# Own angles and tables beside the gates' last piece, and a prologue with other hands: ScalarE squares head 0's queries, GpSimd scales the keys' rotary columns

## The chip, the cores and the metric

The kernel runs on the 8 cores of one Trainium2 chip, as one program. Each core has its own five engines (TensorE for matrix products, VectorE, ScalarE, GpSimd, and SyncE, which only issues transfers), its own SBUF and its own PSUM. The cores don't talk to each other: each takes one quarter of one of the two sequences. The metric is the device time of an execution in microseconds (us), set by the slowest core; lower is better.

## The reference, cut to what matters

One layer of a bidirectional hybrid encoder: 2 sequences of 8192 tokens, width 1024. A mixer with two groups (a gated linear recurrence in both directions, and latent attention with 8 heads), a cross-attention to 256 memory tokens, and a feed-forward part. The change lies in the mixer, between the recurrence's gates and the attention's first head. This is what is computed there:

```python
def rope_tables(positions):
    inv = ROPE_THETA ** (-jnp.arange(0, QK_ROPE, 2, dtype=jnp.float32) / QK_ROPE)
    ang = positions.astype(jnp.float32)[..., None] * inv
    return jnp.cos(ang), jnp.sin(ang)

def rg_lru(x, w_a, b_a, w_i, b_i, lam, reverse):
    r = jax.nn.sigmoid((block_diag(x, w_a) + b_a).astype(jnp.float32))
    i = jax.nn.sigmoid((block_diag(x, w_i) + b_i).astype(jnp.float32))
    log_a = -LRU_C * r * jax.nn.softplus(-lam.astype(jnp.float32))
    a = jnp.exp(log_a)
    mult = jnp.sqrt(-jnp.expm1(2.0 * log_a))
    b = mult * (i * x.astype(jnp.float32))
...
def mla_attention(proj, cos, sin, q_a_norm, w_uq, kv_a_norm, w_ukv, q_norm, k_norm):
    B_, S_, _ = proj.shape
    c_q = rms_norm(proj[..., OFF_CQ:OFF_CKV], q_a_norm)
    c_kv = rms_norm(proj[..., OFF_CKV:OFF_KR], kv_a_norm)
    k_rope = proj[..., OFF_KR:IN_COLS]
    q = (c_q @ w_uq).reshape(B_, S_, MLA_HEADS, QK_HEAD)
    kv = (c_kv @ w_ukv).reshape(B_, S_, MLA_HEADS, QK_NOPE + V_DIM)
    k_nope, v = kv[..., :QK_NOPE], kv[..., QK_NOPE:]
    k_rope_h = jnp.broadcast_to(k_rope[:, :, None, :], (B_, S_, MLA_HEADS, QK_ROPE))
    k = jnp.concatenate([k_nope, k_rope_h], axis=-1)
    q = rms_norm(q, q_norm)
    k = rms_norm(k, k_norm)
    q = jnp.concatenate([q[..., :QK_NOPE], apply_rope(q[..., QK_NOPE:], cos, sin)], axis=-1)
    k = jnp.concatenate([k[..., :QK_NOPE], apply_rope(k[..., QK_NOPE:], cos, sin)], axis=-1)
...
```

A query or key has 64 plain and 32 rotary columns; the latents are 256 wide for the queries and 128 for the keys, and the keys' rotary part is shared by the heads. Full softmax attention over all 8192 keys follows.

## The kernel before

Each core owns 2048 positions and their two outer neighbours (2050 columns), and computes the keys and values of all 8192 positions of its sequence. The program is written out for each engine by hand, stage by stage. Every engine runs its list strictly in order, and waits on semaphores where it needs another's result.

**Stage A** (to 587 us in the profiled execution) makes the projections and the gates. Its loop, `for i in A_ITERS` (i from -5 to 22), is one software pipeline: window i's gates, block i+2's projection and so on. There are 22 gate windows; the last (i = 21, `NL - 1`) has 409 columns and four channel tiles. For a window ScalarE takes eight tanhs from PSUM (L1523, L1528), four Exps (L1535), a Square (L1540) and a Sqrt (L1542) over all four tiles; VectorE makes four products on the tanh results (L1914) and one on the Sqrt's (L1953). SyncE stores `a` when ScalarE has squared it (L763) and `b` when VectorE has made the last product (L767), and waits for both to land before the stage ends. ScalarE's functions lie in several tables; where the next function isn't in the loaded one, an `ACT_TABLE_LOAD` stands ahead of it, and bears the same line.

At i = 22 (`NL`) no window is left. There VectorE makes the angles of the core's own positions (`own_angles`, L2010 to L2025, nine instructions of 128x514), ScalarE takes their sines (L1592), and VectorE arranges the rotary part of the query weights (L1943, L1944) and writes the tables (`own_tables`, L2032, L2033, ten instructions). The positions were loaded by SyncE behind window 19's store (L774, L776), the query weights by GpSimd (L1041, at i = 20). The stage ends with `end_of_stage` (L742 to L744): each of the five engines drains and then waits until all have.

**The prologue** makes head 0's keys, values and queries. The list `prologue_steps` (L579 to L592), common to all engines, goes over 16 key blocks of 512 keys; in step kb stand `kv` of block kb, `kn` of block kb-1 and `kt` of block kb-2, and then one third of a query block: `q`, `qss` or `qn` by kb % 3. There are five query blocks of 410 columns; the last goes first.

- `kv`: TensorE multiplies (L1149), ScalarE squares the 64 plain key columns and copies the values (L1608, L1609), VectorE sums the squares and adds the rotary part's sum (`dve_k_sum`, L2088, L2090), GpSimd takes the root, a power of -0.5 on 128x4 (`key_root`, L879).
- `kn`: VectorE scales the plain columns from PSUM (L2094) and the 32 rotary columns from SBUF (L2095) by the root, and writes both, as bf16, to one of two tiles.
- `kt`: TensorE transposes the four tiles (L1156), ScalarE copies them to the key array (L1615).
- `kx` (every fourth block): TensorE brings the shared rotary columns of 2048 keys into rows (L1172), ScalarE copies them (L1600).
- `q`: TensorE multiplies into bank 4 (L1138); VectorE copies that to SBUF as `QAF` (`dve_q`, L2061) and squares it (L2063). `qss`: TensorE sums the squares over the partitions (L1144), ScalarE takes Ln and Exp (L1483, L1485). `qn`: VectorE scales the queries (`dve_qn`, L2070), and writes plain and turned columns (L2072 to L2077).

Ahead of the steps VectorE copies a row of sums (L2099, 2.29 us), and behind them it adds two such rows (L2123).

**Attention** follows (first matmul L1223, its Exp L1634), with the later heads' keys and queries made beside it by the same helpers `dve_q`, `dve_qn`, `dve_k_sum` and `dve_kn`, and behind it the output projections, the cross-attention and the feed-forward part. Their order is not touched by the change.

## Time and profile before

| what | value |
|---|---|
| time, three executions | 2416.27, 2417.20, 2421.78 us (median 2417.20) |
| the profiled execution | 2407.69 us |
| its span, slowest core (core 7) | 2406.0 us |
| spans of the 8 cores | 2396.0 to 2406.0 us |
| TensorE, VectorE, ScalarE, GpSimd busy | 81%, 70%, 76%, 23% of the span |
| stage A, prologue | 0 to 586.7 us, 586.7 to 642.6 us |
| granted TensorE clock, mean | 0.923 of full speed |

The profile is of one execution, on its slowest core. A share of the span is a mean over stages with different limits, so for a change in one place the rows of that place have to be read. In a row in order of time stand the start (us from the span's start), the busy time of the row (us), engine, line, operation, what is written and read with its size, the count, and in brackets how long the engine had been idle before and what ended that. PE is TensorE, DVE VectorE, ACT ScalarE, POOL GpSimd, SP SyncE; a q behind the name means the engine's queue of instructions that issue or wait.

### The profile page before, as it was taken

What the parts mean: (1) busy time and instruction counts of PE and PEld (TensorE: products, weight loads), DVE (VectorE), ACT (ScalarE), POOL (GpSimd) and SP (SyncE); (2) the same over time, 40 slices, a digit from 0 to 9 for tenths busy, and PEclk for the clock granted to TensorE, in tenths of its full rate; (3) what the DMA queues carried; (4) which work ended last, traced back from release to release, by engine and by line L of the source; (5) the groups of instructions that cost most, each with busy time, mean ns of one, the idle gap of its engine ahead of it and who ended that gap; (6) DMA issues with size and microseconds to landing.
All of it is one profiled execution on the core that took longest, in us unless ns stands there. A gap on an engine that the chain in (4) does not pass through costs nothing.

```text
span 2406.0 us, 52171 instructions; the slowest of 8 cores (2396.0 to 2406.0 us)
## 1 busy us (share of the span) xinstructions
PE 1950.2 (81%) x16917; PEld 1085.9 (45%) x16917; DVE 1694.1 (70%) x3338; ACT 1826.9 (76%) x2197; POOL 557.8 (23%) x530
## 2 busy tenths in 40 slices
PE   3667766752698888989899888898887699999997
PEld 1222222311355555555555555565443245555554
DVE  2797888887776766757575868611456499889986
ACT  3698889996699889999999999998456464444440
POOL 3444544443222211212121222200101010001100
PEclk9888888865699999999999999999999899999999
DMA  7445555626032322223233222160103043324406
GB/s 154 88 127 117 138 127 120 141 98 147 15 91 53 79 82 56 68 53 89 68 82 73 53 51 65 42 135 1 57 1 36 1 48 42 44 27 49 49 1 140
DMA packets 158468, 174.99 MB, mean 73 GB/s; under 512 B 64960, under 2 KB 131008, under 8 KB 156672
## 3 DMA queue, kind: packets, MB, share of 16 engines
q1 hardware_dynamic: 75152, 124.98, 18.5%
q0 software_dynamic: 83056, 46.67, 15.4%
q8 instruction: 147, 2.41, 0.5%
q14 instruction: 113, 0.93, 0.2%
HBM read 163.69 MB, written 54.61 MB: 91 GB/s over the span
## 4 chain that ended last, share of the span: by engine, by line
PE 34%; ACT 32%; DVE 15%; issue 12%; DMA 4%; POOL 2%; ACTq 1%; DVEq 1%; SPq 0%; POOLq 0%
ACT arena L1634 23%; PE psum L1444 9%; PE psum L1458 6%; PE psum L1223 4%; PE psum L1073 3%; DMA arena<-w_in 2%; DMA arena<-xt 2%; PE psum L1236 2%; DVE arena L2330 2%; ACT arena L1503 1%; DVE arena L1852 1%; PE psum L1395 1%; PE psum L1115 1%; PE psum L1375 1%; ACT arena L1535 1%
## 5 line engine op out<-in xcount | busy, mean ns | idle before, releaser
L1634 ACT ACTIVATE arena<-psum 128x1024 bf16<-128x1024 f32 x1024 | 988.4, 1023 | 52.7 <-PE psum L1223 47.6
L1223 PE MATMUL psum<-arena 96*128 96x512 bf16 x2048 | 615.3, 381 | 83.4 <-ACT arena L1634 57.1
L1236 PEld LDWEIGHTS psum<-arena 128*128 128x128 bf16 x8192 | 386.6, 98 | 251.8 <-issue 18.7
L1236 PE MATMUL psum<-arena 128*128 128x65 bf16 x8192 | 416.3, 193 | 4.3 <-DVE arena L2136 2.9
L1444 PE MATMUL psum<-arena 128*128 128x412 bf16 (+1 forms) x1760 | 323.9, 337 | 5.4 <-DVE arena L2330 2.4
L1742 ACT ACTIVATE arena<-psum,arena 128x410 f32<-128x410 f32 (+1 forms) x220 | 150.3, 692 | 230.8 <-PE psum L1444 197.4
L2330 DVE SCALAR_TENSOR_TENSOR arena<-psum,arena 128x410 f32<-128x410 f32 (+1 forms) x440 | 273.6, 642 | 27.3 <-ACT arena L1742 4.4
L879 POOL TENSOR_TENSOR arena<-arena 128x4 f32<-128x4 f32 x128 | 156.5, 1223 | 569.2 <-DVE arena L2090 569.2
L1073 PE MATMUL psum<-arena 128*128 128x512 bf16 (+1 forms) x1008 | 248.5, 406 | 30.7 <-DVE arena L1823 25.8
L1444 PEld LDWEIGHTS psum<-arena 128*128 128x128 bf16 x1760 | 169.3, 97 | 146.4 <-issue 14.0
L1223 PEld LDWEIGHTS psum<-arena 96*128 96x128 bf16 x2048 | 137.5, 97 | 166.9 <-issue 143.9
L1073 PEld LDWEIGHTS psum<-arena 128*128 128x128 bf16 x1008 | 103.8, 107 | 178.7 <-issue 88.5
L1852 DVE SCALAR_TENSOR_TENSOR arena<-arena 128x512 f32<-128x512 f32 (+2 forms) x264 | 180.1, 739 | 2.6 <-DVE arena L1834 2.6
L1458 PE MATMUL psum<-arena 128*128 128x410 bf16 (+1 forms) x880 | 166.5, 336 | 7.5 <-DVE arena L2346 5.7
L1088 PE MATMUL psum<-arena 128*128 128x512 bf16 (+2 forms) x176 | 60.7, 448 | 92.8 <-ACT arena L1528 59.4
L1024 POOL CAST arena<-arena 128x512 bf16<-128x512 f32 (+2 forms) x88 | 91.9, 1049 | 181.2 <-DVE arena L1852 179.9
L932 POOL DMA_DIRECT2D arena<-w_up x44 | 38.8, 893 | 365.8 <-PE psum L1444 305.6
L1458 PEld LDWEIGHTS psum<-arena 128*128 128x128 bf16 x880 | 85.5, 97 | 75.5 <-issue 9.4
L1115 PE MATMUL psum<-arena 128*128 128x512 bf16 (+1 forms) x136 | 49.4, 529 | 85.8 <-ACT arena L1503 83.6
L2346 DVE TENSOR_TENSOR arena<-arena,psum 128x410 f32<-128x410 f32 (+1 forms) x200 | 108.7, 576 | 11.5 <-PE psum L1458 11.5
L1018 POOL TENSOR_SCALAR arena<-arena 128x512 f32<-128x512 f32 (+2 forms) x88 | 89.5, 1024 | 70.7 <-DVE arena L1914 70.4
L2163 DVE COPY arena<-psum 128x256 f32<-128x256 f32 x112 | 47.3, 422 | 82.9 <-PE psum L1149 81.3
(252 smaller groups left out, 2740.3 us busy)
## 6 DMA issues: line engine op xcount, KB each, us to landing
ab<-arena SPq DMA_DIRECT2D x24, 1024.0 KB, 5.7
arena<-ab SPq DMA_DIRECT2D x48, 512.0 KB, 6.6
arena<-xt POOLq DMA_DIRECT2D x20, 1024.0 KB, 12.8
ab<-arena SPq DMA_DIRECT2D x16, 820.0 KB, 5.2
arena<-ab SPq DMA_DIRECT2D x32, 410.0 KB, 5.7
arena<-w_up POOLq DMA_DIRECT2D x44, 256.0 KB, 5.4
arena<-roots SPq DMA_DIRECT2D x35, 205.0 KB, 4.8
arena<-xt SPq DMA_DIRECT2D x4, 1640.0 KB, 9.8
```

Source lines behind the costliest of these rows:

```text
L879: pool.tensor_tensor(out=c, in0=c, in1=NEGH[:, 0:1].to_broadcast([128, 4]), op=ALU.pow).then_inc(rk.s, rk.tick(h, kb))
L1024: pool.tensor_copy(out=XCB3[:, ct, 0:n], in_=XC3[:, ct, 0:n]).then_inc(xcb.s, xcb.tick(w, ct))
L1073: ins = pe.matmul(ps[g % 2][:, 0:n], lhsT=w3[:, kc, u * 128:(u + 1) * 128], rhs=x_of(k)[:, kc, :], start=(kc == 0), stop=(kc == 7))
L1223: ins = pe.matmul(ps[2 * (i % 2) + half], lhsT=kt[0:96, t * 128:(t + 1) * 128], rhs=qt[0:96, q0 + 512 * half:q0 + 512 * (half + 1)], start ...
L1236: ins = pe.matmul(acc3(j // 4)[:, j % 4, 0:65], lhsT=PT[i % 4][:, 128 * j:128 * j + 128], rhs=vv3[:, t, 0:65], start=(t == 0 and j % 4 == ...
L1444: ins = pe.matmul(ps[g % 5][:, 0:n + 2], lhsT=WUP4[j % 4][:, kc, s, :], rhs=HNT3[:, kc, t0:t0 + n + 2], start=(kc == 0), stop=(kc == 7))
L1458: ins = pe.matmul(ps[5 + gd % 3][:, 0:n], lhsT=WDN[r % 2][jj][:, k * 128:(k + 1) * 128], rhs=ACTT[r % 2][jj][:, q0:q0 + n], start=(jj == 0 ...
L1634: act.activation(out=PT[i % 4], in_=psum[:, b:b + 1024], func=AF.Exp).then_inc(ex.s, ex.tick(i))
L1742: act.activation(out=c_[:, 0:n], in_=ps[(2 * it + s) % 5][:, 1:n + 1], func=AF.Identity, scale=PP[:, fwo + 3 * chn + 1:fwo + 3 * chn + 2], ...
L1852: dve.scalar_tensor_tensor(out=XC3[:, ct, 0:n], in0=tap_src(w, ct, tp), scalar=PP[:, cwo + tp:cwo + tp + 1], in1=XC3[:, ct, 0:n], op0=ALU. ...
L2330: dve.scalar_tensor_tensor(out=c_[:, 0:n], in0=ps[g % 5][:, tp:tp + n], scalar=PP[:, fwo + 3 * chn + tp:fwo + 3 * chn + tp + 1], in1=c_[:, ...
L2346: dve.tensor_tensor(out=x, in0=x, in1=ps[5 + dn_no(r, b, k) % 3][:, 0:n], op=ALU.add).then_inc(dn_add.s, dn_add.tick(r, b, k))
```

## The change

In stage A, VectorE's `own_angles` moves from i = 22 to i = 21, ahead of the four products on the tanh results; the query weights' arrangement and `own_tables` move to i = 21 too, ahead of the product on the Sqrt's result. ScalarE's two Sins move from the end of i = 22 to i = 21, between the eight tanhs and the four Exps.

In the prologue, ScalarE squares the queries, straight from PSUM (bank 4), in the step `q`; VectorE does nothing in that step any more, and its `dve_qn` reads head 0's queries from bank 4 in place of `QAF`. So TensorE may write the next query block to the bank only when `dve_qn` has scaled the last (`bq_w` "rb"). The 32 rotary columns of the keys are scaled by GpSimd, behind its root of the same block: it waits for the transposes of two blocks before (which read the tile it writes), for its own root, and after the multiply for that itself. TensorE's transposes wait for both writers. Later heads are made as before.

```diff
--- before.py
+++ after.py
@@ -882,6 +882,14 @@
                 if step[0] == "kv":
                     kb = step[2]
                     key_root(0, kb)
+                    if kb % 4 == 0:
+                        pool.wait_ge(kx_w.s, kx_w.at(kb // 4))
+                    if kb >= 2:
+                        pool.wait_ge(kt_mm.s, kt_mm.at(0, kb - 2))
+                    pool.wait_ge(rk.s, rk.at(0, kb))
+                    pool.tensor_tensor(out=KNP[kb % 2][:, :, 64:96], in0=KRT3[:, 4 * kb:4 * kb + 4, :], in1=key_col(0, kb, 32), op=ALU.mult).then_inc(
+                        rk.s, rk.tick("n", kb))
+                    pool.wait_ge(rk.s, rk.at("n", kb))
             for step in attention_steps():
                 what, h = step[0], step[1]
                 if what == "kv":
@@ -1140,7 +1148,7 @@
 
         def pe_qss(pe, h, qi, bank):
             n = qblocks[qi][1]
-            pe.wait_ge(bq_w.s, bq_w.at(h, qi, "sq"))
+            pe.wait_ge(p_sq.s, p_sq.at("q", qi))
             pe.matmul(bank[:, 0:n], lhsT=ONESB[0:96, 0:128], rhs=SQQ[0:96, 0:n], start=True, stop=True).then_inc(bq_ss.s, bq_ss.tick(h, qi))
 
         def pe_kv(pe, h, kb, bank):
@@ -1151,7 +1159,11 @@
             ins.then_inc(kv_mm.s, kv_mm.tick(h, kb))
 
         def pe_kt(pe, h, kb, bank, kn3):
-            pe.wait_ge(kn.s, kn.at(h, kb))
+            if h:
+                pe.wait_ge(kn.s, kn.at(h, kb))
+            else:
+                pe.wait_ge(kv_w.s, kv_w.at(0, kb))
+                pe.wait_ge(rk.s, rk.at("n", kb))
             for i in range(4):
                 ins = pe.transpose(bank.bitcast(BF16)[0:96, i * 128:(i + 1) * 128], kn3[:, i, :], IDENT)
             ins.then_inc(kt_mm.s, kt_mm.tick(h, kb))
@@ -1185,7 +1197,7 @@
                     pe_kt(pe, 0, kb, ps[3], KNP[kb % 2])
                 elif what == "q":
                     if last_q is not None:
-                        pe.wait_ge(side.s, side.at("q", 0, last_q))
+                        pe.wait_ge(bq_w.s, bq_w.at(0, last_q, "rb"))
                     pe_q(pe, 0, step[2], ps[4])
                 elif what == "qss":
                     if last_q is not None:
@@ -1527,6 +1539,10 @@
                             act.wait_ge(b_st.s, b_st.at(i - 2))
                         act.activation(out=ti(i)[:, ct, 0:n], in_=ps[5 + 2 * (ct % 2)][:, 0:n], func=AF.Tanh, bias=lcol(80, kw, ct), scale=0.5).then_inc(
                             g_t.s, g_t.tick(i, ct, 1))
+                if i == NL - 1:
+                    for what, y in (("s", PS), ("c", PC)):
+                        act.wait_ge(rope.s, rope.at("o" + what))
+                        act.activation(out=y, in_=y, func=AF.Sin, scale=2.0 * np.pi * 0.999999).then_inc(sine.s, sine.tick("o" + what))
                 gate_branch(i + 2, (0, 1))
 
                 if 0 <= i < NL:
@@ -1586,10 +1602,6 @@
                         act.wait_ge(rope.s, rope.at(what, k // NB))
                         act.activation(out=y, in_=y, func=AF.Sin, scale=2.0 * np.pi * 0.999999).then_inc(sine.s, sine.tick(what, k // NB))
                 gate_branch(i + 2, (2, 3))
-                if i == NL:
-                    for what, y in (("s", PS), ("c", PC)):
-                        act.wait_ge(rope.s, rope.at("o" + what))
-                        act.activation(out=y, in_=y, func=AF.Sin, scale=2.0 * np.pi * 0.999999).then_inc(sine.s, sine.tick("o" + what))
 
         def act_prologue(act):
             for step in prologue_steps():
@@ -1614,6 +1626,11 @@
                         act.wait_ge(kr_sum.s, kr_sum.at("copy"))
                     act.activation(out=KT[0][0:96, kb * 512:kb * 512 + 512], in_=ps[3].bitcast(BF16)[0:96, 0:512], func=AF.Copy).then_inc(
                         p_kt.s, p_kt.tick(kb))
+                elif what == "q":
+                    qi = step[2]
+                    n = qblocks[qi][1]
+                    act.wait_ge(bq_mm.s, bq_mm.at(0, qi))
+                    act.activation(out=SQQ[0:96, 0:n], in_=ps[4][0:96, 0:n], func=AF.Square).then_inc(p_sq.s, p_sq.tick("q", qi))
                 elif what == "qss":
                     qi = step[2]
                     n = qblocks[qi][1]
@@ -1907,6 +1924,8 @@
                     for u in range(2):
                         evac(k, u)
 
+                if i == NL - 1:
+                    own_angles(dve)
                 if 0 <= i < NL:
                     n = wins[i][3]
                     for ct in range(4):
@@ -1936,15 +1955,14 @@
                 if i == NL - 1:
                     dve.wait_ge(kr_mm.s, kr_mm.at("all"))
                     dve.tensor_scalar(out=KRSS, in0=ps[0][:, 0:NKT], scalar1=96.0 * EPS, scalar2=None, op0=ALU.add).then_inc(kr_w.s, kr_w.tick("all"))
-                if i == NL:
-                    own_angles(dve)
+                if i == NL - 1:
                     dve.wait_ge(wuq_in.s, wuq_in.at(1))
                     for c2 in range(2):
                         dve.tensor_copy(out=WQA4[:, c2, :, 96:112], in_=WQA4[:, c2, :, 80:96])
                         ins = dve.tensor_copy(out=WQA4[:, c2, :, 112:128], in_=WQA4[:, c2, :, 64:80])
                     ins.then_inc(wqa.s, wqa.tick("rot"))
 
-                if i == NL:
+                if i == NL - 1:
                     own_tables(dve)
                 if 0 <= i < NL:
                     n = wins[i][3]
@@ -2067,7 +2085,7 @@
             r, qt = slice(64, 96), QT[h % 2]
             q0, n = qblocks[qi]
             dve.wait_ge(*((q_in.s, q_in.at(h, qi)) if h else (bq_rb.s, bq_rb.at(h, qi))))
-            dve.tensor_tensor(out=QAF[:, 0:n], in0=QAF[:, 0:n], in1=QRB[:, 0:n], op=ALU.mult).then_inc(bq_w.s, bq_w.tick(h, qi, "rb"))
+            dve.tensor_tensor(out=QAF[:, 0:n], in0=(QAF if h else ps[4])[:, 0:n], in1=QRB[:, 0:n], op=ALU.mult).then_inc(bq_w.s, bq_w.tick(h, qi, "rb"))
             dve.wait_ge(bq_w.s, bq_w.at(h, qi, "rb"))
             dve.tensor_scalar(out=qt[0:64, q0:q0 + n], in0=QAF[0:64, 0:n], scalar1=GQK[0:64], scalar2=None, op0=ALU.mult)
             dve.tensor_tensor(out=QE1[r, 0:n], in0=QAF[r, 0:n], in1=TAB[r, q0:q0 + n], op=ALU.mult)
@@ -2091,7 +2109,10 @@
 
         def dve_kn(dve, h, kb, src3, kn3):
             dve.wait_ge(rk.s, rk.at(h, kb))
-            dve.tensor_tensor(out=kn3[:, :, 0:64], in0=src3, in1=key_col(h, kb, 64), op=ALU.mult).then_inc(kv_w.s, kv_w.tick(h, kb))
+            ins = dve.tensor_tensor(out=kn3[:, :, 0:64], in0=src3, in1=key_col(h, kb, 64), op=ALU.mult)
+            ins.then_inc(kv_w.s, kv_w.tick(h, kb))
+            if h == 0:
+                return
             dve.tensor_tensor(out=kn3[:, :, 64:96], in0=KRT3[:, 4 * kb:4 * kb + 4, :], in1=key_col(h, kb, 32), op=ALU.mult).then_inc(
                 kn.s, kn.tick(h, kb))
 
@@ -2109,14 +2130,10 @@
                     dve_k_sum(dve, 0, kb, KQP[kb % 2])
                 elif what == "kn":
                     kb = step[2]
-                    if kb % 4 == 0:
-                        dve.wait_ge(kx_w.s, kx_w.at(kb // 4))
                     if kb >= 2:
                         dve.wait_ge(kt_mm.s, kt_mm.at(0, kb - 2))
                     dve.wait_ge(p_v.s, p_v.at(kb))
                     dve_kn(dve, 0, kb, ps[kb % 3].rearrange("p (t c) -> p t c", c=128)[:, :, 0:64], KNP[kb % 2])
-                elif what == "q":
-                    dve_q(dve, 0, step[2], ps[4])
                 elif what == "qn":
                     dve_qn(dve, 0, step[2])
             dve.wait_ge(kr_sum.s, kr_sum.at("copy"))
```

## Rows read from the trace of the kernel before

**Rows 1.** Page; prologue: PE, PEld, DVE, ACT, POOL busy, clock, DMA share, GB/s.

```profile
span 2406.0 us, 52171 instructions; the slowest of 8 cores (2396.0 to 2406.0 us)
...
586.70:642.70 56.00, 25.41 (x208) 17.42 (x209) 42.51 (x104) 27.44 (x63) 19.01 (x20) 0.50 0.31 66
```

**Rows 2.** VectorE in order of time, end of stage A.

```profile
564.56 1.39 DVE L1914 SCALAR_TENSOR_TENSOR arena<-arena 128x409 f32<-128x409 f32 x2
...
574.32 1.86 DVE L1953 TENSOR_TENSOR arena<-arena 128x1636 f32<-128x1636 f32 x1 [6.48 <-ACT arena L1542]
576.10 0.42 DVE L2013 CAST arena<-arena 128x514 f32<-128x514 int32 x1
...
580.69 0.69 DVE L2024 TENSOR_TENSOR arena<-arena 128x514 f32<-128x514 f32 x1
...
582.10 1.98 DVE L2032 TENSOR_SCALAR arena<-arena 32x512 f32<-32x512 f32 x4
...
586.79 2.29 DVE L2099 COPY arena<-arena 32x8192 bf16<-32x8192 bf16 x1 [0.27 <-DVEq L743]
```

**Rows 3.** ScalarE in order of time, end of stage A.

```profile
566.89 2.58 ACT L1535 ACTIVATE arena<-arena 128x409 f32<-128x409 f32 x4
...
571.26 1.28 ACT L1542 ACT_TABLE_LOAD   x1
572.56 1.66 ACT L1542 ACTIVATE arena<-arena 128x1636 f32<-128x1636 f32 x1
579.60 1.28 ACT L1592 ACT_TABLE_LOAD   x1 [5.38 <-DVE arena L2024]
```

**Rows 4.** Last store: issue, landing. Query weights' landing (line 1041).

```profile
576.31 0.51 SPq L767 DMA_DIRECT2D ab<-arena  x1
...
ab<-arena SPq DMA_DIRECT2D x1, 818.0 KB, 3.9
...
DMA to landing us min/median/max: 6.5/7.0/7.5
```

**Rows 5.** VectorE in order of time, one turn of the prologue.

```profile
628.54 0.42 DVE L2088 TENSOR_REDUCE arena<-arena 128x4 f32<-128x256 f32 x1 [0.17 <-DVE arena L2077]
...
629.31 0.42 DVE L2094 TENSOR_TENSOR arena<-psum,arena 128x256 bf16<-128x256 f32 x1
629.65 0.28 DVE L2095 TENSOR_TENSOR arena<-arena 128x128 bf16<-128x128 f32 x1
629.85 0.58 DVE L2061 COPY arena<-psum 128x410 f32<-128x410 f32 x1
...
633.47 0.42 DVE L2088 TENSOR_REDUCE arena<-arena 128x4 f32<-128x256 f32 x1 [0.99 <-ACT arena L1608]
...
634.78 0.58 DVE L2070 TENSOR_TENSOR arena<-arena 128x410 f32<-128x410 f32 x1
...
637.93 0.42 DVE L2088 TENSOR_REDUCE arena<-arena 128x4 f32<-128x256 f32 x1 [0.17 <-DVE arena L2077]
```

**Rows 6.** TensorE in order of time, prologue.

```profile
588.02 0.89 PE L1138 MATMUL psum<-arena 128*128 128x410 bf16 x2
...
630.08 0.63 PE L1156 MATMUL psum<-arena 128*96 128x128 bf16 x4 [2.72 <-DVE arena L2095]
```

**Rows 7.** ScalarE in order of time, prologue.

```profile
592.13 1.28 ACT L1483 ACT_TABLE_LOAD   x1 [2.04 <-PE psum L1144]
...
630.81 0.59 ACT L1615 ACTIVATE arena<-psum 96x512 bf16<-96x512 bf16 x1 [2.64 <-PE psum L1156]
631.86 0.60 ACT L1483 ACTIVATE arena<-psum,arena 128x410 f32<-128x410 f32 x1 [0.45 <-PE psum L1144]
...
633.00 0.37 ACT L1608 ACTIVATE arena<-psum 128x256 f32<-128x256 f32 x1
```

**Rows 8.** GpSimd: a root in order of time; line 1018 (min/median/max).

```profile
629.37 1.01 POOL L879 TENSOR_TENSOR arena<-arena 128x4 f32<-128x4 f32 x1 [3.46 <-DVE arena L2090]
...
L1018 POOL TENSOR_SCALAR arena<-arena x88: 678/1004/2102, 67.8 to 555.7; 128x512 f32<-128x512 f32 x48, 128x410 f32<-128x410 f32 x32, 128x409 f32<-128x409 f32 x8
```

## The prediction

> **What bounds the kernel now.** I read the page first, then each engine's rows in order of time around the two places that the change touches: the end of the gates' last piece (stage A, up to 586.7 us) and the prologue behind it, in which head 0's keys and queries are made, up to the first attention matmul at 642.7 us. Both are stretches in which the 1760 us of attention and feed-forward behind them can't have begun, so what is saved there is saved at the end, unless something later gives it back.
>
> In the prologue TensorE stands at 0.50 of its clock and works 25.4 of 56 us, ScalarE 27.4, VectorE 42.5 [rows 1]: VectorE is the fullest engine, but it isn't full, so a chain over several engines has to be followed. One turn of it takes three key blocks and one query block. I read it from start to start in the turn from 628.54 [rows 5]: block sums 628.54, block 11's normed keys 629.31, their 32 rotary columns 629.65, the queries' copy out of PSUM 629.85 (1.31 after the start); then the square and TensorE's sum over it, until ScalarE's Ln at 631.86 (2.01), its Exp, and the next block's squares at 633.00 (1.14) [rows 7]; VectorE, idle for 0.99, goes on at 633.47 (0.47), begins the normed queries at 634.78 (again 1.31) and comes to the next turn at 637.93 (3.15). That is 1.31 + 2.01 + 1.14 + 0.47 + 1.31 + 3.15 = 9.39 us a turn. There are four such turns (blocks 3 to 15), an incomplete one ahead and a short tail.
>
> At the end of stage A the chain is: last Sqrt of ScalarE from 572.56 [rows 3], VectorE's product 574.32 to 576.18, angles from 576.10, tables from 582.10, and the prologue's first copy at 586.79 [rows 2]. Beside it the store of the product goes out at 576.31 and lands 3.9 us later [rows 4]; SyncE has to have it landed too before the stage ends, but that is over by 580.2, long before the tables.
>
> **Part 1, angles and tables go ahead of the product.** VectorE comes to the last piece at 564.56 [rows 2]. There the nine angle instructions now stand, with the four products on the tanh results behind them. The positions were loaded some 10 us earlier (their DMAs go out at SyncE behind window 19), so nothing waits for them. The nine take what they take now, 576.10 to 581.39 (580.69 plus its 0.70) [rows 2]: 5.3 us, to 569.85. ScalarE is through its tanhs at 566.9 and waits for the first angle. Now its Sin load begins 3.50 after the angles' start (579.60 against 576.10) [rows 2, 3]; so it begins at 568.06 and ends at 569.34. The second Sin has to wait for the last angle, 569.95, and takes 0.63 (half of 1.22 for the pair): 570.57. Before, tanh and Exp stood behind one another with no load; now Exp needs one, 1.28 [rows 3], so Exp starts at 571.87 in place of 566.89: **4.98 late**. All that follows it moves with it: Sqrt 577.5, the product 579.30 to 581.2, the store 581.29, landed 3.9 later at 585.2.
>
> VectorE meanwhile does the four products (2.1 us, to 572.0), then waits for the query weights (two DMAs of GpSimd, issued 565.0 and 565.9, landed 7.5 later at most [rows 4]: 573.4), turns them (0.5) and writes the tables (582.10 to 586.53, 4.4 us): done at 578.4, 0.9 ahead of the Sqrt. So 9.7 us of VectorE's work find cover, but ScalarE's chain grows by 5.0, and the store, which was hidden by the tables, ends the stage. VectorE restarts some 0.1 behind its landing: 585.4 against 586.79, **−1.4 us** for an edit that moves 10. Bounds: with a landing of 5.6 to 5.9, as such stores show under other traffic, +0.6; −1.4 is already the fastest landing. I take −1.4, since in that stretch no other transfer is left.
>
> The Trainium skill (ScalarE: Activation LUTs, "What ACT_TABLE_LOAD costs") puts a change of table set at 2.66 us, load plus drain. The trace has no drain: the load of 571.26 ends at 572.54 and Sqrt starts at 572.56 [rows 3]. By the rule Exp would be another 1.4 to 2.8 late and part 1 would come to between 0 and +1.4; by the row it is the 1.28 counted above.
>
> **Part 2, head 0's queries and keys.** VectorE loses, per query block, the copy (0.58, 0.68 to the next start) and the square (0.58, about 0.5); per key block the rotary columns (0.28, 0.20 to the next start) [rows 5]. That is 5 × 1.18 + 16 × 0.20 = 9.1 us of its issue time. ScalarE gets five squares 96x410 from PSUM, about 0.59 each like its Ln of the same width (631.86) [rows 7]; they stand in the step before the sum, where it waits anyway (its copy at 630.81 [rows 7] can't start before the transposes of 630.08 [rows 6]). GpSimd gets 16 multiplies 128x128; no row has one. Above: GpSimd's scalings of 128x409 to 128x512, 2.10 at worst and 1.00 in the median [rows 8]; below: 0.28, VectorE's time for the same [rows 5]. They are three to four times as wide, so I take a third of the median and 0.1 for what doesn't shrink with it, 0.43. Behind a root of 1.01 [rows 8] and three hops of 0.1 to 0.15 GpSimd needs 1.8 of the 3.1 us of a block, so even at 1.00 it is not late, and I count nothing for it.
>
> What is late next: not VectorE alone. The square is now ready early, but TensorE has its sum queued behind the transposes of the keys normed at the turn's start, and ScalarE has to copy those transposes out before its Ln. The new turn, again from start to start: sums to normed keys 0.77, their duration 0.42 [rows 5] and the hop to TensorE 0.15 (as from the rotary columns' end, 629.93, to 630.08); transposes to ScalarE's copy 0.73 (630.08 to 630.81) [rows 6, 7]; 0.48 from one such copy to ScalarE's next instruction (0.59 less the overlap with its successor); Ln to next squares 1.14; to VectorE 0.47; sums and normed keys without rotary part 1.11; queries 3.15. Sum 8.42 (0.77 + 0.42 + 0.15 + 0.73 + 0.48 + 1.14 + 0.47 + 1.11 + 3.15): **−0.97 a turn**, so −3.9 for four, where VectorE's own relief would be 1.78 a turn; the other 0.8 become idle time of VectorE in front of its block sums.
>
> The incomplete first turn: ScalarE's first Ln has its table load at 592.13 [rows 7], after VectorE's long copy (2.29 from 586.79 [rows 2]), block sums, copy and square. With the change the square comes from ScalarE behind the query matmul (588.02 + 0.89 [rows 6], a hop of 0.1, 0.59), the sum takes 0.5 and two hops, and the load starts at 590.4: −1.7, and −0.2 for the rotary columns behind it. The tail (block 14's keys, two rounds of transposes and copies) loses one rotary step: −0.2. Together 3.9 + 1.9 + 0.2 = **−6.0 us**. Bounds: VectorE's full relief, −9.1; and −4, if two thirds of the hops that I left out of the new turn (each 0.05 to 0.2) turn up.
>
> **The sum.** −1.4 − 6.0 = −7.4 us on a span of 2406.0 in an execution of 2407.69 us; that execution ran 9.5 below the median of the timed ones, 2417.2. The prologue has the same rows on each core, shifted, so I carry the difference over: 2417.2 − 7.4 = 2409.8.
>
> **Rivals.**
> (a) *A port between GpSimd and VectorE.* GpSimd's scalings run beside VectorE's taps, and take 0.68 to 2.10 us where their width differs by a quarter only [rows 8]: something stretches them. The new multiplies fall beside VectorE's query work. If each held VectorE for its whole 0.43, that is 16 × 0.43 = +6.9: 2416.7; if only the one in three that falls on VectorE's two-input work in a turn does, 5 × 0.43 = +2.2: 2412.0. Against it: the roots (two inputs in SBUF, 1.01 long) lie beside VectorE's copies and products now, and these take 0.58 and 0.28 with or without one. The Trainium skill (SBUF — State Buffer, "SBUF: two separate sides") describes such a port as an exclusive lock of the two engines for whole instructions; by it the upper figure would be the right one.
> (b) *The query weights come late.* The angles now run on VectorE at 564.6 to 569.9, just while GpSimd writes the weights' descriptors (565.0 to 566.8). For it: a 0.9 us margin only. If they land 3 us later, at 576.4, tables end at 581.3 and the product with its store is 2.0 late: part 1 is +0.6, the whole −5.4: 2411.8. Against it: these DMAs take 6.5 to 7.5 now, beside other products of VectorE.
> (c) *The head start is lost behind.* The eight spans lie between 2396.0 and 2406.0 with the same program [rows 1], so what comes behind the prologue can stretch by more than the whole gain; if the slowest core is set there, the time is 2417.2. Against it: nothing in the 1760 us waits for a clock of its own; attention begins in each core when the prologue ends.
> (d) *GpSimd becomes the bound, and it is slower than before.* The root of the next block is queued behind the multiply. Per block GpSimd then needs 1.01 + 0.35 + p; against 2.8 us a block (8.42 / 3) it decides from p = 1.45 on, and eats the whole 7.4 from p = 1.9. At the worst row's 2.10 a block takes 3.46: 16 × 0.65 = +10.4, so +3.0: 2420.2. For it only that GpSimd's instructions can stretch to 2.10; against it that this is one of 88 and three times as wide.
>
> **How the numbers follow.** Forecast 0.62, with its own range of 2407 to 2413; (a) 0.10; (b) 0.10; (c) 0.14; (d) 0.04. The predicted time is the forecast's, 2409.8. Range 2404 to 2417: down to the full relief of VectorE (−9.1 − 1.4 = −10.5, 2406.7) and the spread of the timed runs, up to (c), with only half of (c) and (d) left out. What a measurement of this kernel can tell is 0.2%, 4.8 us: faster by more is the forecast but for its weakest tenth, and half of (a) and (b): 0.69; within it is (c) and the other halves: 0.27; slower (d): 0.04.
>
> **What would show it.** Right: VectorE's first angle at about 564.6 and Exp's new table load behind Sin; Sqrt some 5 us later; tables ended ahead of the product; the prologue begun by the landing of the last store and not by VectorE, about 585.4; turns of 8.4 with VectorE waiting for ScalarE's squares; GpSimd's multiply near 0.43; first attention matmul at about 635. Wrong: a stage end later than 586.7 (the store, or the weights), a turn over 9, GpSimd's instructions touching one another, or a first matmul at 635 with a span that is no shorter.

## The result, and the profile after

The changed kernel takes 2407.33 us (median of seven executions, 2403.61 to 2507.71) where the kernel before takes 2417.2 (median of seven). The ratio is 0.9961, with a 95% interval of 0.9945 to 0.9977: 9.4 us faster, between 5.6 and 13.3. In some executions of either kernel the cores of one die show a lower granted clock and take longer, such as that of 2507.71: all ratios, and the medians from here on, are of the other executions. Timed again, at the end of the study, it took 2403.35 beside 2410.37: ratio 0.9972 [0.9960, 0.9985], 6.7 us faster. The prediction was 2409.8, with a gain of 7.4.

Its profiled execution took 2408.17 us, and the slowest core's span is 2406.5, no shorter than before [rows 1]. The mean of the eight spans went from 2402.7 to 2400.6. So the gain has to be looked for in the two stretches that the change touches, by marks that every core has.

Page of the changed kernel, and the window of its prologue (columns as in [rows 1]; the window begins 0.1 us ahead of VectorE's long copy and ends about where TensorE starts on attention):

```profile
span 2406.5 us, 52223 instructions; the slowest of 8 cores (2393.8 to 2406.5 us)
...
581.00:632.10 51.10, 24.69 (x207) 17.14 (x207) 34.47 (x78) 29.37 (x68) 25.65 (x36) 0.50 0.33 73
```

VectorE's 42.5 us of [rows 1] have become 34.5, but the prologue is only 4.8 shorter: 3.2 us of what VectorE gave up turned into idle time. ScalarE got 1.9 more, GpSimd 6.6. The clock is 0.50 in both.

The first mark is the time from the last window's first tanh to VectorE's restart behind stage A (the long copy, L2120); the second from there to attention's first Exp; the third from that to the end. Means over the eight cores of one profiled execution each, us:

| kernel | first tanh to restart | restart to first Exp | first Exp to end |
|---|---|---|---|
| before | 24.17 | 56.94 | 1761.0 |
| after | 24.61 | 52.13 | 1763.5 |
| after, again | 24.58 | 52.12 | 1758.1 |

In each stretch ahead of attention before's eight cores agree within 0.02, and after's in the second within 0.04; in after's first they lie between 23.7 and 25.3. So part 1, forecast at −1.4, cost **+0.4**, and part 2, forecast at −6.0, gave **−4.8**. That is −4.4 us, less than what was timed both times. The third stretch, where both programs are the same, lies between 1757 and 1767 from core to core in one execution of before, and between 1759 and 1773 in one of after.

VectorE of the changed kernel in order of time, end of stage A (core 1, whose first tanh is at 557.46):

```profile
559.39 0.75 DVE L2031 CAST arena<-arena 128x514 f32<-128x514 int32 x1
560.25 0.71 DVE L2033 TENSOR_SCALAR arena<-arena 128x514 f32<-128x514 f32 x1
561.07 0.77 DVE L2035 TENSOR_SCALAR arena<-arena 128x514 f32<-128x514 f32 x1
...
564.91 0.69 DVE L2042 TENSOR_TENSOR arena<-arena 128x514 f32<-128x514 f32 x1
565.78 2.07 DVE L1933 SCALAR_TENSOR_TENSOR arena<-arena 128x409 f32<-128x409 f32 x4 [0.18 <-DVE arena L2042]
567.76 0.22 DVE L1957 TENSOR_SCALAR arena<-psum 128x64 f32<-128x64 f32 x1
568.02 0.20 DVE L1961 COPY arena<-arena 128x128 bf16<-128x128 bf16 x1
...
572.77 0.22 DVE L2051 TENSOR_SCALAR arena<-arena 32x2 f32<-32x2 f32 x1
575.07 1.86 DVE L1971 TENSOR_TENSOR arena<-arena 128x1636 f32<-128x1636 f32 x1 [2.08 <-ACT arena L1558]
581.12 2.29 DVE L2120 COPY arena<-arena 32x8192 bf16<-32x8192 bf16 x1 [4.18 <-SPq L743]
```

The angles start 1.93 behind the tanh, as they were forecast to (564.56 in [rows 2] is 1.94 behind), and the tables end at 572.99, 2.08 ahead of the product. But the three first of the nine take 0.75, 0.71 and 0.77; the first took 0.42 in [rows 2]. All nine end 6.21 behind their start, not 5.3. And the last row shows who ends the stage: VectorE sits idle for 4.18 us until SyncE has the store landed, where before it waited 0.27 [rows 2]. On all eight cores VectorE restarts 0.17 us behind the landing.

ScalarE, same core and stretch:

```profile
563.83 0.63 ACT L1545 ACTIVATE arena<-arena 128x514 f32<-128x514 f32 x1 [1.98 <-DVE arena L2042]
565.69 0.63 ACT L1545 ACTIVATE arena<-arena 128x514 f32<-128x514 f32 x1 [1.23 <-DVE arena L2042]
566.34 1.28 ACT L1551 ACT_TABLE_LOAD   x1
567.64 2.59 ACT L1551 ACTIVATE arena<-arena 128x409 f32<-128x409 f32 x4
...
572.02 1.28 ACT L1558 ACT_TABLE_LOAD   x1
573.31 1.66 ACT L1558 ACTIVATE arena<-arena 128x1636 f32<-128x1636 f32 x1
```

There is no load ahead of the Sins: the table in place for the tanhs serves them too. Nothing is gained by it, as the second Sin waits 1.23 us for the second angle anyway. Exp gets its load of 1.28, and starts 10.18 behind the first tanh. VectorE's last product, 11.70 behind it before [rows 2], is 17.61 behind it now: 5.9 late, where 4.98 were forecast.

GpSimd, same core, while the angles run:

```profile
556.94 2.91 POOL L1032 CAST arena<-arena 128x409 bf16<-128x409 f32 x2 [0.57 <-DVE arena L1869]
559.80 1.80 POOL L1049 DMA_DIRECT2D arena<-w_uq  x2
561.60 0.55 POOL L1051 DMA_DIRECT2D arena<-w_ukv  x1
```

From 556.94 to 562.15 GpSimd is busy with casts and then with issuing the weights' loads, and the three stretched angle instructions lie in that.

VectorE in one turn of the new prologue, start to start 618.80 to 627.44, and the end:

```profile
618.80 0.42 DVE L2106 TENSOR_REDUCE arena<-arena 128x4 f32<-128x256 f32 x1 [0.17 <-DVE arena L2095]
...
619.57 0.42 DVE L2112 TENSOR_TENSOR arena<-psum,arena 128x256 bf16<-128x256 f32 x1
...
623.07 0.42 DVE L2106 TENSOR_REDUCE arena<-arena 128x4 f32<-128x256 f32 x1 [1.90 <-ACT arena L1620]
...
624.18 0.58 DVE L2088 TENSOR_TENSOR arena<-psum,arena 128x410 f32<-128x410 f32 x1
...
625.30 0.69 DVE L2091 TENSOR_TENSOR arena<-arena 32x410 f32<-32x410 f32 x1
...
627.44 0.42 DVE L2106 TENSOR_REDUCE arena<-arena 128x4 f32<-128x256 f32 x1 [0.17 <-DVE arena L2095]
...
629.84 4.42 DVE L2140 TENSOR_TENSOR arena<-arena 32x8192 bf16<-32x8192 bf16 x1
```

TensorE and ScalarE in the same turn:

```profile
620.25 0.63 PE L1168 MATMUL psum<-arena 128*96 128x128 bf16 x4 [2.55 <-DVE arena L2112]
```

```profile
620.98 0.59 ACT L1627 ACTIVATE arena<-psum 96x512 bf16<-96x512 bf16 x1 [2.47 <-PE psum L1168]
621.47 0.59 ACT L1495 ACTIVATE arena<-psum,arena 128x410 f32<-128x410 f32 x1
...
622.60 0.37 ACT L1620 ACTIVATE arena<-psum 128x256 f32<-128x256 f32 x1
```

The turn runs as forecast: normed keys 0.77 behind the start, transposes, ScalarE's copy at 620.98, Ln 0.49 behind it, the next squares 1.13 later, VectorE 0.47 after that. VectorE now waits 1.90 for them, where it waited 0.99 [rows 5]. The turn takes 8.64.

GpSimd's new multiplies, all of them (group of a line; before the bar the busy time of all and the mean of one in ns) and the last ones in order of time:

```profile
L890 POOL TENSOR_TENSOR arena<-arena 128x128 bf16<-128x128 f32 x16 | 6.7, 419 | 2.3
```

```profile
625.05 0.50 POOL L890 TENSOR_TENSOR arena<-arena 128x128 bf16<-128x128 f32 x1
...
629.42 0.40 POOL L890 TENSOR_TENSOR arena<-arena 128x128 bf16<-128x128 f32 x1
```

The multiply was put at 0.43 and takes 0.42. The one at 625.05 takes 0.50, and VectorE's product beside it, at 625.30, 0.69 where the same instruction takes 0.58 with GpSimd idle (a turn earlier, at 616.78). The last one ends at 629.82, and VectorE's long add, the only two-input instruction of its length in the prologue, starts at 629.84; the experiments come back to these 0.02 us.

### The profile page after: what moved, and what is told of

It reads as the page before. It is cut to its first block, busy times and chain, and to the rows that moved or that the text cites. A ratio compares the mean times of both kernels' runs of the same rounds, so it can differ in the third digit from the quotient of the medians.

```text
span 2406.5 us, 52223 instructions; the slowest of 8 cores (2393.8 to 2406.5 us)
## 1 busy us (share of the span) xinstructions
PE 1951.9 (81%) x16917; PEld 1087.2 (45%) x16917; DVE 1686.0 (70%) x3312; ACT 1828.6 (76%) x2202; POOL 565.9 (24%) x546
## 4 chain that ended last, share of the span: by engine, by line
ACT 35%; PE 34%; DVE 13%; issue 12%; DMA 3%; POOL 2%; ACTq 1%; DVEq 1%; SPq 0%; POOLq 0%
ACT arena L1651 24%; PE psum L1456 9%; PE psum L1470 6%; PE psum L1081 4%; PE psum L1235 3%; DMA arena<-w_in 2%; ACT arena L1551 2%; DVE arena L2347 2%; PE psum L1407 2%; ACT arena L1515 1%; PE psum L1248 1%; PE psum L1387 1%; PE psum L1123 1%; ACT arena L1535 1%; PE psum L1390 1%
## 5 line engine op out<-in xcount | busy, mean ns | idle before, releaser
L1248 PEld LDWEIGHTS psum<-arena 128*128 128x128 bf16 x8192 | 386.6, 98 | 258.4 <-issue 23.7
L1988 DVE TENSOR_TENSOR_SCAN arena<-arena 128x512 f32<-128x512 f32 (+2 forms) x88 | 103.9, 1181 | 1.0 <-DVE arena L1806 0.5
```

The source lines that it names most:

```text
L1248: ins = pe.matmul(acc3(j // 4)[:, j % 4, 0:65], lhsT=PT[i % 4][:, 128 * j:128 * j + 128], rhs=vv3[:, t, 0:65], start=(t == 0 and j % 4 == ...
L1988: dve.tensor_tensor_scan(out=b[:, rv], data0=a[:, rv], data1=b[:, rv], initial=CAR[:, init:init + 1], op0=ALU.mult, op1=ALU.add).then_inc( ...
```

## The experiments

All ratios are against the kernel before, run beside the kernel on the same chip; in brackets is the 95% interval. Marks are those of the table above. "First" is the stretch from the tanh to the restart, "second" from the restart to the first Exp.

**Which part gives what: each alone.** e1 has only the hunks of stage A, e2 only those of the prologue.

> Only the change in stage A (own angles, sines, tables one window earlier); the prologue is as before. Path theory: ScalarE's chain grows by a table load and the wait for the second angle, the last store ends the stage; from the last window's first tanh to VectorE's restart 23.7 us where before had 24.2, so -0.5 us, within noise of no change (ratio 0.999 to 1.001). Rival (the edit is worth what it moves, 9.7 us of VectorE's work): 2407 us, ratio 0.996. Rival (the weights land late): VectorE idles ahead of its copies of the weights and the stage ends later, +2 us.

> Only the change in the prologue; stage A is as before. Path theory: from VectorE's restart to the first attention matmul 51.0 us in place of 55.8, -4.8 us, ratio 0.998; if the time does not pass on to the end (rival c) ratio 1.000. If the measured -9.4 us of the whole change is all here, ratio 0.996.

Measured: part 1 alone 2410.29, ratio 0.9989 [0.9972, 1.0006]; first 24.67, where 23.7 was expected, second 56.93. The prologue alone 2403.2, ratio 0.9968 [0.9950, 0.9986]; first 24.17, second 52.07, which is 51.0 to the first matmul, as expected. The marks add up: +0.5 is part 1's, −4.87 the prologue's, and neither touches the other's stretch. No gain of part 1 can be told from nothing by its time, and by its rows it has none.

**Inside the prologue.** e3 has only ScalarE's squares and the scaling from PSUM:

```diff
+                elif what == "q":
+                    ...
+                    act.activation(out=SQQ[0:96, 0:n], in_=ps[4][0:96, 0:n], func=AF.Square).then_inc(p_sq.s, p_sq.tick("q", qi))
...
-                elif what == "q":
-                    dve_q(dve, 0, step[2], ps[4])
```

and e4 only GpSimd's multiply with its waits (the hunks that begin at lines 882, 1151 and 2091, and the wait for `kx_w` taken off VectorE).

> Only ScalarE's square of head 0's queries (and VectorE's reading them from PSUM); keys and stage A as before. Path theory: a turn of three key blocks goes from 9.55 to about 9.2 us (TensorE's transposes, ScalarE's copy of them and Ln in its way), the incomplete first turn loses 1.7 us: -3 us in the prologue, 52.8 us, ratio 0.9987. Rival (VectorE is the bound, each instruction taken off it counts): 5 x 1.18 = -5.9 us, 49.9 us.

> Only GpSimd's multiply of the keys' rotary columns; queries and stage A as before. Path theory: each key block loses 0.2 us on VectorE's way and a turn two of three of them: 16 blocks give at most -3.2, I expect -1.5 to -2.5 us in the prologue (about 53.8 us), less what GpSimd's multiply stretches VectorE's products (0.1 us a turn). Rival (a port between the two): VectorE's products of 0.58 take 0.9 to 1.0 where a multiply lies beside, and the prologue gets no shorter, 55.8 us or more.

Measured: e3 2407.62, ratio 0.9983 [0.9965, 1.0000]; second 52.76, so −4.2; turns of 8.89, 9.31, 8.89, 8.82. e4 2407.19, ratio 0.9982 [0.9964, 1.0000]; second 55.66, so −1.3; turns of 9.10, 9.59, 9.23, 9.10. Before, the four turns take 9.46, 9.88, 9.46 and 9.39, in the changed kernel 8.64, 9.12, 8.91 and 8.64. The queries gave more than the 3 us expected, the keys a little less than the 1.5 to 2.5. The queries are worth three times the keys, and together they give 4.8 and not 5.5: once VectorE no longer copies and squares the queries, part of what the keys' columns free is idle time (in the last full turn VectorE waits 1.60 us for ScalarE's squares in e3 and 1.90 in the changed kernel).

**What lengthens part 1: GpSimd's weight loads, in part.** e8 is the changed kernel with GpSimd's weight loads one window earlier, so that it is through with them when the angles start:

```diff
-                if i == NL - 2:
+                if i == NL - 3:
```

> The changed kernel, but GpSimd issues the loads of the query and key weights one window earlier (i = 19 in place of 20), so that the angles don't run beside its writing of descriptors. Theory (that writing stretches the first three angle instructions from 0.42, 0.49 and 0.43 to 0.75, 0.71 and 0.77): all nine take 5.3 us again in place of 6.2, the second Sin, Exp and Sqrt come 0.9 us earlier, restart 22.8 us after the last window's first tanh. Rival (they are slow there for another reason, such as the stores): still 6.2 and 23.7. In the time neither can be told from no change.

Measured: 2407.23, ratio 0.9976 [0.9959, 0.9992]; first 24.66, where 22.8 was expected, second 52.12. VectorE of e8 in order of time (core 5, first tanh at 561.77):

```profile
563.71 0.75 DVE L2031 CAST arena<-arena 128x514 f32<-128x514 int32 x1
564.57 0.49 DVE L2033 TENSOR_SCALAR arena<-arena 128x514 f32<-128x514 f32 x1
565.16 0.43 DVE L2035 TENSOR_SCALAR arena<-arena 128x514 f32<-128x514 f32 x1
...
578.80 1.86 DVE L1971 TENSOR_TENSOR arena<-arena 128x1636 f32<-128x1636 f32 x1 [2.22 <-ACT arena L1558]
587.34 2.29 DVE L2120 COPY arena<-arena 32x8192 bf16<-32x8192 bf16 x1 [6.68 <-SPq L743]
```

The second and third instruction are back at 0.49 and 0.43, and the nine take 5.61. So the stretching of these two comes with GpSimd's issuing of the weights' loads. It isn't the transfers themselves: in the changed kernel they land 5.7 to 8.0 us behind their issue, but the later casts beside them take 0.43 to 0.46, as before. The first, still at 0.75, lies beside GpSimd's last casts, so 0.3 of the 0.9 us remains, and the expected 5.3 was not reached. The product is 17.03 behind the tanh, 0.59 earlier than in the changed kernel. But the stage doesn't end earlier: VectorE waits 6.68 us for the store here, and over the eight cores this store landed 5.5 us behind its issue in the mean, not 4.8. What one step gave, the landing took; why it took longer, no run shows.

**The same work, put where ScalarE isn't in its way.** e5 is the changed kernel with another order in the last window: the angles behind the four products, the Sins behind the Sqrt, the tables behind the last product. The tanhs, Exps and Sqrt then stand as before.

```diff
@@ ScalarE, i == NL - 1
-   tanhs, Sins, Exps, Square, Sqrt
+   tanhs, Exps, Square, Sqrt, Sins
@@ VectorE, i == NL - 1
-   own_angles, products on the tanhs, weights' arrangement, own_tables, last product
+   products on the tanhs, own_angles, weights' arrangement, last product, own_tables
```

> The changed kernel, but in the last window VectorE makes the angles behind the four products on the tanh results (where it stood idle 6.5 us before), ScalarE takes the sines behind its Sqrt, and VectorE writes the tables behind the last product. Path theory: Exp, Sqrt, last product and store stand as before the change, so the store lands 17.6 us after the window's first tanh, and the tables end at 18.1: VectorE restarts 18.4 us after that tanh, where the changed kernel has 23.7 and before 24.2. -5.3 us against the changed kernel, ratio to before about 0.9955 - 0.002. Rival (the end of the stage is set by something else, such as GpSimd's weight loads, which drain 11.5 us): restart at 20 us or later, gain under 3.7.

Measured: 2407.11, ratio 0.9975 [0.9959, 0.9991]; first 19.16, where 18.4 was expected, second 52.12. VectorE of e5 (core 7, first tanh at 566.13), then its ScalarE:

```profile
571.12 0.43 DVE L2030 CAST arena<-arena 128x514 f32<-128x514 int32 x1
...
577.83 1.86 DVE L1968 TENSOR_TENSOR arena<-arena 128x1636 f32<-128x1636 f32 x1
...
583.99 0.22 DVE L2050 TENSOR_SCALAR arena<-arena 32x2 f32<-32x2 f32 x1
584.93 2.29 DVE L2119 COPY arena<-arena 32x8192 bf16<-32x8192 bf16 x1 [0.72 <-SPq L743]
```

```profile
576.06 1.66 ACT L1554 ACTIVATE arena<-arena 128x1636 f32<-128x1636 f32 x1
577.74 1.28 ACT L1604 ACT_TABLE_LOAD   x1
579.04 1.15 ACT L1604 ACTIVATE arena<-arena 128x514 f32<-128x514 f32 x2
```

The last product stands 11.70 behind the tanh, as before the change; the angles, 5.3 us from 571.12 on, stand in the 6.48 us that VectorE waited there [rows 2], the Sins lie beside the product, and VectorE's tables beside the store, so that only 0.72 of waiting is left. The stage is 5.0 us shorter than before and 5.4 shorter than with the change. It would be shorter still, but the store lands 5.2 us behind its issue in the mean of the cores. And here the query weights do come late on some cores: VectorE waits 0.53 us for them on the core shown and 1.41 on core 3, where the product and all behind it are 0.8 late.

**What holds the turn: the keys' transposes ahead of the sum and the Ln.** e6 is the changed kernel with one line of `prologue_steps` moved: the query's third of a step stands ahead of the keys' `kt`.

```diff
+                if kb // 3 < nqb:
+                    yield (("q", "qss", "qn")[kb % 3], 0, order[kb // 3])
                 ... the yield of kt
-                if kb // 3 < nqb:
-                    yield (("q", "qss", "qn")[kb % 3], 0, order[kb // 3])
```

> The changed kernel, but in every step of the prologue the query's third stands ahead of the transposes (kt) in the engines' common order, so that TensorE sums the query squares and ScalarE takes their Ln before the transposes that wait for VectorE's normed keys. Theory (in a turn ScalarE's copy of those transposes and TensorE's transposes stand in front of Ln): a turn goes from 8.8 to 7.3 to 7.8 us and VectorE stops waiting for ScalarE's squares; prologue 51.0 to 46.4 us, -4.6, ratio to the changed kernel 0.998. Rival (GpSimd's root and multiply set the turn): it stays at 8.8.

Measured: 2405.27, ratio 0.9976 [0.9945, 1.0006]; first 24.75, second 47.85; turns of 7.51, 8.16, 7.85, 7.52. VectorE of e6 in one turn (core 2):

```profile
598.89 0.42 DVE L2106 TENSOR_REDUCE arena<-arena 128x4 f32<-128x256 f32 x1
...
602.03 0.42 DVE L2106 TENSOR_REDUCE arena<-arena 128x4 f32<-128x256 f32 x1 [0.77 <-ACT arena L1620]
...
606.40 0.42 DVE L2106 TENSOR_REDUCE arena<-arena 128x4 f32<-128x256 f32 x1 [0.17 <-DVE arena L2095]
```

The wait for ScalarE's squares is 0.77 in place of 1.90, and the turn 1.13 shorter, by just that. Over the four turns this is 4.3 us by the marks, nearly as much as the whole change of the prologue gave. The times of e5 and e6 alone don't show their gains: their ratios, 0.9975 and 0.9976, are no better than the changed kernel's, 0.9961 and 0.9972. Only both edits together show it.

**Both.** e7 is e5 and e6 together, and e11 is the same kernel once more, beside the changed kernel (e12).

> Both of the last two edits on top of the changed kernel. If they add: -5.3 - 4.6 = -9.9 us against the changed kernel, and against before -5.3 (by the profiles) to -9.4 (by the times) more: 2398 us, ratio 0.992 to 0.994. If what comes behind takes it back (rival c), no faster than the changed kernel, 0.996.

> The changed kernel with both later edits once more (sines last, sum ahead of the transposes), for its time beside the changed kernel on the same chip: prologue 47.9 us, 18.9 us from the last window's first tanh to VectorE's restart. Against before, by the profiles, -5.2 - 9.0 = -14.2 us: ratio 0.994. If something behind takes it back: 0.997 or more.

> The changed kernel itself once more. By the profiles it is worth +0.4 (end of stage A) - 4.8 (prologue) = -4.4 us, ratio 0.998; by its first timing -9.4 us, 0.996. If the second holds, there is a gain that the rows up to the attention's start do not show.

Measured: e7 took 2399.66, the median of only two executions, ratio 0.9947 [0.9928, 0.9965]; first 18.98, second 47.88. e11 took 2394.41 (2391.48 to 2398.2), ratio 0.9936 [0.9922, 0.9949]; first 19.18, second 47.88. e12 is the changed kernel, 2403.35, ratio 0.9972 [0.9960, 0.9985]. The version with both orders is 15.4 us faster than the kernel before by the ratio; its marks say −5.0 and −9.1, so −14.1. Beside the changed kernel it is 8.9 us faster by medians, where the marks say 9.7, and the two intervals don't touch.

**GpSimd and VectorE at one time.** e9 and e10 are the changed kernel with the multiply done three and five times over (the same result), each with its own wait, so that GpSimd takes about 1.5 and 2.6 us for what takes 0.42:

```diff
+                    for j in range(2):      # 4 in e10
+                        pool.tensor_tensor(out=KNP[kb % 2][:, :, 64:96], ...).then_inc(rk.s, rk.tick("x", kb, j))
+                        pool.wait_ge(rk.s, rk.at("x", kb, j))
```

> The changed kernel with GpSimd's multiply of the rotary columns done three times, each waiting for the last: p = 0.4 + 2 x 0.55 = 1.5 us. By the prediction's rival (d) GpSimd becomes the bound at p = 1.45, by the measured turn of 8.83 us at (2.94 - 1.15 - 0.2 =) 1.6: the prologue grows by 0 to 1 us, 52.1 to 53.1. If it were bound by GpSimd already: 16 x 1.1 = +17.6 us, 69.7.

> The same with five multiplies: p = 0.4 + 4 x 0.55 = 2.6 us, over the point from which GpSimd decides. A block then takes 1.15 + 2.6 + 0.2 = 3.95 us in place of 2.94: 16 x 1.0 = +16 us, prologue 68 us. If VectorE's and ScalarE's chain hides it still: under 55.

Measured: e9 2412.27 in one execution; second 57.81, 5.7 more than in the changed kernel, where 0 to 1 was expected. GpSimd of e9 in order of time, then VectorE (core 0; L891 is the extra multiplies, L894 the original):

```profile
637.07 1.10 POOL L891 TENSOR_TENSOR arena<-arena 128x128 bf16<-128x128 f32 x2
...
640.07 5.09 POOL L891 TENSOR_TENSOR arena<-arena 128x128 bf16<-128x128 f32 x2
645.30 0.40 POOL L894 TENSOR_TENSOR arena<-arena 128x128 bf16<-128x128 f32 x1
```

```profile
640.48 4.42 DVE L2144 TENSOR_TENSOR arena<-arena 32x8192 bf16<-32x8192 bf16 x1
```

Two multiplies that take 1.10 elsewhere in the same kernel take 5.09 when VectorE's long add falls on them. The first had begun 0.41 ahead of the add; they end at 645.16, 0.26 behind its end at 644.90. So GpSimd stood still for the length of the add, and the last block's transposes and all behind them with it. That is 4.0 of the 5.7 us. The other 1.7 lie in the first, incomplete turn (0.45 longer), in the second full turn (9.68 for 9.12) and in the rest of the tail; their causes stay open. e10 shows the same stop: its last four extra multiplies take 6.18 us, beside the same add, where four take 2.03 otherwise. In the changed kernel the last multiply is through 0.02 us before the same add starts: it doesn't meet it, by the order of VectorE's own work (both wait for the same root), but with little to spare.

e10 took 2426.28 in one execution, 15.9 more than the kernel before beside it (2410.37); second 76.48, 24.3 more than in the changed kernel, where 16 was expected. GpSimd of e10, middle and end of the prologue (core 0):

```profile
622.46 1.01 POOL L879 TENSOR_TENSOR arena<-arena 128x4 f32<-128x4 f32 x1 [0.20 <-POOL arena L894]
623.61 2.37 POOL L891 TENSOR_TENSOR arena<-arena 128x128 bf16<-128x128 f32 x4
...
626.88 1.10 POOL L879 TENSOR_TENSOR arena<-arena 128x4 f32<-128x4 f32 x1 [0.20 <-POOL arena L894]
...
657.09 6.18 POOL L891 TENSOR_TENSOR arena<-arena 128x128 bf16<-128x128 f32 x4
```

The two roots shown follow one another at 4.42 us, with GpSimd idle for its own waits only, and a block takes 4.0 to 4.2 in the mean of a turn: GpSimd is the bound, at more than the 2.8 us that a block has in the forecast turn.

## Why the prediction was right, and where it was not

The forecast total, −7.4, lies inside both timed intervals (−13.3 to −5.6, and −9.6 to −3.6), and the kernel is faster. But both of its terms were too large, in the same direction, and the rows account for −4.4 only. That the total came near is luck: the timed difference is 2 to 5 us more than the marks show. What that rest is stays open. It isn't in the two stretches, whose marks hardly differ between two executions of the changed kernel (24.61 and 24.58, 52.13 and 52.12 us). Two things speak for a spread of the times. The third stretch, with the same program, differs by more than this between these two executions (1763.5 and 1758.1). And over all the versions that were timed with a ratio, what was timed less what the marks say goes from 5.0 us more gain (the changed kernel) to 3.8 us less (e5), with both signs among them. No run shows it for this difference itself.

*What bounds the kernel.* Right. What is saved in the two stretches is saved at the end: e11 took 14.1 out of them, and is 15.4 faster (12.3 to 18.8). And VectorE is the fullest engine of the prologue without being its bound: it lost 8.0 us of work, and the stretch got 4.8 shorter.

*Part 1, −1.4 forecast, +0.4 measured.* The step that failed is the duration of the angles, with the term of the landing. "The nine take what they take now" was 5.3 for 6.2, because they were moved beside GpSimd's casts and its issuing of the weights' loads (e8 shows it for 0.6 of the 0.9; the 0.3 beside the casts was read, not tested); since the second Sin waits for the last of them, and Exp for that Sin, all 0.9 are on the path: the product is 5.9 late and not 4.98. The landing was taken from the one core that sets the time, 3.9 [rows 4], with the reason that no other transfer is left in that stretch. Before, the same store lands in 3.9, 5.1, 3.9, 4.7, 4.7, 3.9, 4.7 and 3.9 us on the eight cores, and after in 5.1, 3.9, 5.0, 4.0, 5.2, 4.8, 5.5 and 5.1. So half of this miss could have been seen before (the mean was 4.3, not 3.9), and the other half is new: the mean is 4.8 now. It is 4.3 to 4.4 in the runs whose stage A is as before (e2, e3, e4), and 4.8 to 5.5 in all with angles and tables moved; what slows it there was not tested. With 4.8 another 0.9 are gone (the bounds given held it, with 5.6 to 5.9 at their other end). Together 1.8, the whole difference. Right were: the start of the angles, the load of 1.28 ahead of Exp, the tables ended ahead of the product, and the store as the end of the stage. Wrong without a price was the load ahead of the Sins, which isn't there.

The Trainium skill (ScalarE: Activation LUTs, "What ACT_TABLE_LOAD costs") with its 2.66 us a change for load and drain is not what happens here: the load at 572.02 takes 1.28 and Sqrt starts at 573.31, and the same holds for the one at 566.34. The measurement decides; part 1 came out in that page's range for another reason.

*Part 2, −6.0 forecast, −4.8 measured.* The first, incomplete turn went from 12.95 to 11.01, −1.94 for −1.9. The multiply was sized right. The full turns were put at 8.42 against 9.39, −0.97 each; they take 8.83 against 9.55 in the mean, −0.72. In the turn shown 0.22 were missing, in two steps of 0.11: TensorE starts 0.68 behind the start of the normed keys (620.25 against 619.57), forecast at 0.42 + 0.15, and the queries take 3.26 and not 3.15, as one of their products takes 0.69 and not 0.58 beside GpSimd's multiply. The transposes now wait for two writers and not one; whether the first 0.11 is that wait was argued and not tested. That is the step that failed: two terms of the new turn's sum were too small. The 0.68 stands in all four turns, and the queries take 3.26, 3.25, 3.19 and 3.26, which makes 0.8 of the 1.0 us missed in the turns. The other 0.2 comes from reading one turn for four. The second has ScalarE's `kx` copy of 0.48 on the way, but it had that before too, so this costs the forecast nothing. In the third VectorE reaches the queries 0.35 later than in the turn shown, and before that turn was only 0.07 longer. The tail, forecast at −0.2, is 4.70 for 4.69. So 1.0 + 0.2 = 1.2 is the whole miss; it is inside the bounds given, of −9.1 to −4.

That ScalarE's copy of the transposes stands ahead of the Ln and so holds the turn was right, and e6 shows it: with the order turned round, the wait it makes shrinks by 1.13 us and the turn with it. That edit moves TensorE's sum as well as ScalarE's Ln, so what each of the two gives stays open.

*The rivals.* (a) The port is real, and cost next to nothing: +0.1 a turn. Only in the long two-input add does it hold GpSimd for a whole instruction, as e9 shows with 5.09 for 1.10. The Trainium skill (SBUF — State Buffer, "SBUF: two separate sides") tells of such a lock, which a VectorE instruction with two inputs in SBUF takes only against a GpSimd one that reads SBUF, and by which the later of the two waits out the earlier. The run agrees for that add. By its condition only the multiplies that fall on such an instruction are held, so the upper figure of this rival asked for more than the lock gives. Beside the short product at 625.30 multiply and product each grew by 0.1 only, and the sixteen multiplies take 0.42 in the mean, so the 0.43 for each of them, the +6.9, didn't come. (b) The weights didn't hold the chain. On the core shown VectorE goes from its last other instruction at 567.76 straight to their arrangement at 568.02, and the tables end 2.1 ahead of the product; on cores 3 and 5 it waits 0.88 and 0.46 us for them, and the tables still end 1.2 and 1.7 ahead. What this rival had seen, that the angles meet GpSimd's issuing of these loads, had its effect on the angles and not on the weights. (c) No sign that the head start is lost: the rest is 1763.5, 1758.1 and, in e11, 1763.1 in the mean, beside 1761.0 before, and what was timed for the change is more than the marks' gain and not less. (d) GpSimd does become the bound, and the kernel slower than before, but with five multiplies and not with one. Its price was counted too low: e10 cost 24.3 and not 16, since the multiplies stretch beside VectorE (2.37 for four at 623.61) and the long add falls on them: of the 24.3, 8.5 lie in the tail.

## What to carry to other kernels

When work is moved beside other work, ask first which engine's chain it is put into: the angles found cover on VectorE and still cost 5.9 us, as ScalarE's Sins stood in front of its Exps; behind the Sqrt they cost nothing. In a pipeline written out by hand, look for an instruction that stands ahead of the critical one and isn't needed by it: one line of order (the sum ahead of the transposes) gave 4.3 us by the marks, nearly as much as all the work moved between engines in the prologue (4.8). Read a duration that ends a stage on all cores, and not on one. And before a turn's new length is multiplied by the number of turns, price each hop and each overlap in it: two steps of 0.11 us made most of what the four turns missed.

## What the runs showed of the hardware

- GpSimd's multiplies stand still while VectorE does a two-input add of 32x8192 bf16: 5.09 us for two multiplies that take 1.10 otherwise, beside an add of 4.42. Beside a product of 0.58 a multiply took 0.50 for 0.40, and the product 0.69.
- VectorE's one-input casts and scalings of 128x514 take 0.71 to 0.77 us while GpSimd casts or issues the weights' loads, and 0.42 to 0.49 without.
- The Sins need no table load behind the tanhs, but Exp needs one behind the Sins (1.28), and none behind the tanhs alone.
- The same store of 818 KB lands in 3.9 to 5.5 us on the eight cores of one execution of the changed kernel, 3.9 to 5.1 in one of the kernel before.
